# Moving one output projection inside the forget attention of a two-layer hybrid block, with its own place for the forget rows

## The chip, the cores and the metric

The kernel runs on one core of a Trainium2 chip. A core has a matrix engine (PE, TensorE) with its weight loads (PEld), a vector engine (DVE), a scalar engine (ACT), GpSimd (POOL) and a queue engine (SP); each works through its own instructions in order and waits on semaphores for the others. The metric is the time of one execution in device microseconds, here the median of three runs.

## The reference

Two layers (DEPTH = 2) of a mixer with three kinds of attention run on 512 rows of width 1024, then one layer of another mixer with a recurrent unit, a dilated attention and a feed-forward part. The change lies in the first two layers. All three kinds of a layer share one input projection and one output projection:

```
p = rms_norm(x) @ w_in
ya = diff_attention(qa, ka, va) * silu(ga)
yb = stick_breaking_attention(qs, ks, vs) * silu(gs)
yc = forgetting_attention(qf, kf, vf, cum_log_f) * silu(gf)
y  = concatenate([ya, yb, yc]) @ w_out
x  = x + rms_norm(y)
```

`diff` (4 heads of two maps), `sb` ("sticks", 8 heads) and `fox` ("forget", 8 heads) each give 512 of the 1536 columns that `w_out` takes, so the output projection is a sum of three products of 512x512 by 512x1024. The forget attention is a causal softmax over 512 keys with a decay term added to the scores, so its rows must be divided by their sums.

## The kernel before

Each float32 product is done in three passes: every operand is split into a high and a low part, and three matmuls (high-high, high-low, low-high) are added in the bank. Weights stream in blocks of 256x512 through a ring of four; ACT makes the high part (L886), POOL the low part (L610). A block is 24 matmuls of 128x512: four tiles (one bank each, banks 0 to 3), two chunks, three passes (L627 to L632; L630 to L632 where the rows are the fixed operand).

`plan` writes one list of steps by hand, STEPS, and every engine walks it in order. Dense work and attention are interleaved by `weave`: it takes segments (dense steps, upto) and spreads a segment's blocks, cut into halves of two tiles (twelve matmuls, a "half block" below), evenly over the attention's half steps up to the number given. A half step is `("att", l, kind, n, part)`; `n` counts the units of one pair of heads and one row tile (16 units, four to a pair of heads, widths 512, 384, 256, 128), and `part` is 0 or 1. "Step n" below is unit n's number. The work in it is pipelined over steps:

- part 0 of step n: PE makes both maps' scores of unit n (L732 to L741), then transposes the first map of unit n-1 (L754). ACT copies these transposes as high part (L1056) and takes the exponentials of unit n (L1038); DVE takes the maxima of unit n (L1411) and then subtracts for the low part of the transposes (L1451).
- part 1: PE transposes the second map of unit n-1; ACT copies, DVE subtracts, and then takes the inverse of the sums of unit n (L1431).

Both maps' transposes go to one bank (BT), so the next transposition waits until DVE has subtracted. When the four units of a pair are turned, PE multiplies with the values (L784, L785) in bank BO, one map in part 1 of steps 4, 8, 12, 16, the other in part 0 of steps 5, 9, 13, 17; ACT and DVE gather the result (L1078, L1478). `row_factors` (L796) spreads the inverses by a matmul, in steps 6, 10, 14 and 17 for pairs 0 to 3; DVE then divides (L1484) and, at the steps of HEADS_AT, multiplies with the gate and splits (L1492, L1495), with ACT's copy between (L1094). The pair is then ready for the output projection, whose blocks wait for the pairs that they read.

The list `parts` sets the dense work beside an attention of kind ki > 0: first the output projection of the kind before (four blocks, `output`) and the second half of the query and key projection (four blocks), over 15 half steps; then the gate's projection (four blocks) up to HEADS_AT[kind][0]; then what the next kind needs. Forget is the last kind, so nothing follows its gate. When a projection ends there is a `drain` step: for queries and keys ACT writes six copies for each two banks (L1000, L1003) and DVE four low parts (L1355, L1359); for the gate ACT loads a table, takes four silu and loads the table back (L967, L990); for an output projection DVE adds four banks to y_acc (L1321). The drain stands in the list behind the block that ended it, and each engine does its part there, ahead of what the list has next.

`keep_busy` (L675) puts four matmuls that nobody reads into steps 13 to 17 of forget, once in each part. y_hl holds an attention's rows, high and low; all kinds use it in turn, which is why ACT waits ahead of a kind's first rows until the output projection of the kind before has read it (`y_half`).

## Time and profile before

| what | us |
|---|---|
| median of 3 runs | 2011.23 |
| the runs | 2008.16 to 2012.11 |
| the profiled execution | 2006.07 |
| its span | 2004.3 |
| PE busy | 1909.6 (95%) |
| ACT busy | 906.0 (45%) |
| DVE busy | 792.4 (40%) |
| POOL busy | 662.9 (33%) |
| mean granted TensorE clock | 0.99 |

PE is busy nearly all the time and 83% of the chain that ended last is PE's. A busy share counts filler as work and does not tell at which clock it ran, so the stage that the change touches is read from the timeline: when each instruction started, how long it took, and how long its engine was idle before it and for whom. The profiled execution is 5 us shorter than the median.

### The profile page before, as it was taken

The numbers are of one execution on the slowest core, as the hardware profiler recorded it, in microseconds if no ns is written. First come the engines' busy times: TensorE is split into PE (matmuls) and PEld (weight loads), VectorE is DVE, ScalarE is ACT, GpSimd is POOL, SyncE is SP. The second block draws the span as 40 slices with busy tenths as digits, with TensorE's granted clock in tenths as the row PEclk, the third lists the DMA queues.
The fourth block names the chain that finished last, engine by engine and source line by source line (L and its number), as shares of the span: only waits on it lengthen the run. The fifth ranks groups of instructions, "written<-read, shape, count | busy, mean of one in ns | idle before, by whom it ended". The sixth has DMA issues, their size and how long they took to land.

```text
span 2004.3 us, 25066 instructions
## 1 busy us (share of the span) xinstructions
PE 1909.6 (95%) x9319; PEld 1549.0 (77%) x9319; DVE 792.4 (40%) x1338; ACT 906.0 (45%) x1775; POOL 662.9 (33%) x278
## 2 busy tenths in 40 slices
PE   8998999988999899999799999999999999999998
PEld 6887777876788777787576788888788878888886
DVE  3434655454543565554546672010350431111002
ACT  4555565453465556544453732333453343233222
POOL 2422323321233223322123453443203433444442
PEclk9998999999999999999999999999999999999999
DMA  4221221211322121221132222222102423322332
GB/s 152 85 74 43 74 73 64 74 64 63 116 80 68 53 74 64 74 74 53 61 139 74 85 95 100 88 85 95 63 1 74 137 75 100 99 95 95 97 101 86
DMA packets 44569, 163.76 MB, mean 82 GB/s; under 512 B 6192, under 2 KB 6448, under 8 KB 43824
## 3 DMA queue, kind: packets, MB, share of 16 engines
q1 hardware_dynamic: 42640, 148.65, 22.6%
q10 hardware_dynamic: 1824, 13.63, 1.8%
q8 instruction: 75, 1.23, 0.2%
q14 instruction: 30, 0.25, 0.0%
HBM read 155.97 MB, written 6.29 MB: 81 GB/s over the span
## 4 chain that ended last, share of the span: by engine, by line
PE 83%; DVE 8%; ACT 5%; issue 3%; DMA 0%; POOL 0%; DVEq 0%; ACTq 0%; POOLq 0%; SPq 0%
PE bank L627 12%; PE bank L629 12%; PE bank L628 12%; PE bank L630 10%; PE bank L632 10%; PE bank L631 10%; PE bank L754 2%; PE bank L771 2%; ACT q_dup L1000 2%; PE bank L732 1%; PE bank L733 1%; PE bank L730 1%; DVE y_tok L1385 1%; PE bank L718 1%; PE bank L785 1%
## 5 line engine op out<-in xcount | busy, mean ns | idle before, releaser
L610 POOL TENSOR_TENSOR w_hl<-w_raw,w_hl 128x1024 fp32r<-128x1024 f32 x274 | 662.7, 2423 | 1317.0 <-ACT w_hl L886 1316.5
L886 ACT ACTIVATE w_hl<-w_raw 128x1024 fp32r<-128x1024 f32 x274 | 288.1, 1058 | 330.2 <-DMA w_raw<-wstream 329.6
L627 PE MATMUL bank<-act_hl,w_hl 128*128 128x512 f32 x1056 | 426.6, 404 | 7.0 <-DVE q_low L1355 4.1
L629 PE MATMUL bank<-act_hl,w_hl 128*128 128x512 f32 x1056 | 414.1, 392 | 0.0
L628 PE MATMUL bank<-act_hl,w_hl 128*128 128x512 f32 x1056 | 413.4, 392 | 0.0
L630 PE MATMUL bank<-w_hl,act_hl 128*128 128x512 f32 x672 | 265.2, 395 | 7.2 <-DVE q_low L1355 4.1
L632 PE MATMUL bank<-w_hl,act_hl 128*128 128x512 f32 x672 | 261.9, 390 | 0.0
L631 PE MATMUL bank<-w_hl,act_hl 128*128 128x512 f32 x672 | 261.7, 389 | 0.0
L627 PEld LDWEIGHTS bank<-act_hl,w_hl 128*128 128x128 f32 x1056 | 200.0, 189 | 50.5 <-issue 7.5
L629 PEld LDWEIGHTS bank<-act_hl,w_hl 128*128 128x128 f32 x1056 | 199.4, 189 | 43.5
L628 PEld LDWEIGHTS bank<-act_hl,w_hl 128*128 128x128 f32 x1056 | 200.2, 190 | 40.0 <-issue 1.9
L630 PEld LDWEIGHTS bank<-w_hl,act_hl 128*128 128x128 f32 x672 | 126.2, 188 | 34.9 <-issue 5.9
L632 PEld LDWEIGHTS bank<-w_hl,act_hl 128*128 128x128 f32 x672 | 126.1, 188 | 26.7
L631 PEld LDWEIGHTS bank<-w_hl,act_hl 128*128 128x128 f32 x672 | 126.3, 188 | 25.0
L1056 ACT ACTIVATE pt_hl<-bank 128x512 fp32r<-128x512 f32 (+3 forms) x128 | 56.0, 437 | 198.1 <-PE bank L754 197.6
L1451 DVE TENSOR_TENSOR pt_hl<-bank,pt_hl 128x512 fp32r<-128x512 f32 (+3 forms) x128 | 62.5, 488 | 161.5 <-ACT pt_hl L1056 161.3
L754 PE MATMUL bank<-ident,probs 128*128 128x128 f32 x508 | 89.4, 279 | 23.9 <-DVE pt_hl L1451 23.7
L1411 DVE TENSOR_REDUCE nmax<-bank 128x1 f32<-128x512 f32 (+3 forms) x128 | 60.0, 487 | 97.5 <-PE bank L741 94.5
L1341 DVE TENSOR_TENSOR probs<-bank,probs 128x512 f32<-128x512 f32 x22 | 15.1, 687 | 186.4 <-PE bank L629 186.4
L754 PEld LDWEIGHTS bank<-ident,probs 128*128 128x128 f32 x508 | 59.8, 143 | 36.8 <-DVE pt_hl L1451 29.4
L1038 ACT ACTIVATE probs<-bank,nmax 128x256 f32<-128x256 f32 (+3 forms) x144 | 73.3, 515 | 19.3 <-DVE nmax L1411 18.5
L1383 DVE TENSOR_TENSOR y_tok<-probs,rope 128x256 f32<-128x256 f32 x10 | 4.3, 425 | 196.0 <-ACT probs L956 196.0
(220 smaller groups left out, 2877.7 us busy)
## 6 DMA issues: line engine op xcount, KB each, us to landing
w_raw<-wstream SPq DMA_DIRECT2D x274, 512.0 KB, 3.5
x_spill<-x_res ACTq DMA_DIRECT2D x2, 2048.0 KB, 7.2
x_res<-x_spill ACTq DMA_DIRECT2D x2, 2048.0 KB, 8.0
x_res<-x SPq DMA_DIRECT2D x4, 512.0 KB, 5.2
g_post<-post_gains ACTq DMA_DIRECT2D x4, 512.0 KB, 3.6
x_res<-x ACTq DMA_DIRECT2D x1, 2048.0 KB, 9.4
out<-x_res SPq DMA_DIRECT2D x4, 512.0 KB, 2.6
probs<-w_gates ACTq DMA_DIRECT2D x1, 1024.0 KB, 9.5
```

The costliest lines, as they stand in the source:

```text
L610: nc.gpsimd.tensor_tensor(w_hl[:, slot, 1].rearrange("p c n -> p (c n)"), w_raw[:, slot, :], w_hl[:, slot, 0].rearrange("p c n -> p (c n)" ...
L627: pe.matmul(out_ap, wh, ah, start=start, stop=False)
L628: pe.matmul(out_ap, wh, al, start=False, stop=False)
L629: return pe.matmul(out_ap, wl, ah, start=False, stop=stop)
L630: pe.matmul(out_ap, ah, wh, start=start, stop=False)
L631: pe.matmul(out_ap, ah, wl, start=False, stop=False)
L632: return pe.matmul(out_ap, al, wh, start=False, stop=stop)
L754: tr = pe.transpose(to[:, kb * P:(kb + 1) * P], probs[:, p_slot(kind, n, a), kb * P:(kb + 1) * P], ident[:, :])
L886: nc.scalar.activation(w_hl[:, b % RING, 0].rearrange("p c n -> p (c n)"), w_raw[:, b % RING, :], ACT.Copy).then_inc(s_high_done, 1)
L1038: nc.scalar.activation(ps if in_bank else row, ps, ACT.Exp, bias=nmax[:, par, b:b + 1], accum_out=sums[:, par, a:a + 1])\
L1411: nc.vector.tensor_reduce(nmax[:, par, a:a + 1], ps[:, 0:nb * P], AX.X, ALU.max, negate=True)\
L1451: nc.vector.tensor_tensor(turned_part(1, a, i), ps.rearrange("p (k q) -> p k q", q=P), turned_part(0, a, i).bitcast(f32), ALU.subtract).th ...
```

## The change

In both layers the output projection of sticks leaves the front of the forget attention's dense work and goes to its end: three of its four blocks are spread over the half steps behind the gate, and the last block with its drain (`left`) comes after the attention, ahead of forget's own output projection. The 15 half steps at the front now have the four blocks of the query and key projection alone. For this sticks' rows must stay in y_hl, so forget has rows of its own, y_fox and raw_fox, at the address of q_dup, the queries, whose pair has been read by then. The first gated rows of forget move from steps 12 and 13 to 13 and 14, and with them the end of the gate's projection. The filler matmuls of forget go. The inverses of a unit are kept as two columns (rinv_fox), and a new DVE step, `widen`, copies those of a pair at once to rinv_wide, which has four places instead of eight.

```diff
-HEADS_AT = {"diff": (10, 13, 16, 18), "sb": (11, 12, 14, 17), "fox": (12, 13, 15, 17), "dil": (8, 13, 17, 18)}
+HEADS_AT = {"diff": (10, 13, 16, 18), "sb": (11, 12, 14, 17), "fox": (13, 14, 15, 17), "dil": (8, 13, 17, 18)}
...
+            left = []
             if ki == 0:
                 parts = [(project("g", l, 0) + project("v", l, 1), done)]
+            elif ki == 1:
+                parts = [(output(l, 0) + project("qk", l, 1, 1), 15), (project("g", l, 1), done)]
             else:
-                parts = [(output(l, ki - 1) + project("qk", l, ki, 1), 15), (project("g", l, ki), done)]
-            ahead = project("qk", l, ki + 1, 0) if more else []
+                parts = [(project("qk", l, 2, 1), 15), (project("g", l, 2), done)]
+                *ahead, block, drain = output(l, 1)
+                left = [block, drain]
+            if more:
+                ahead = project("qk", l, ki + 1, 0)
             parts.append((ahead + (project("v", l, 2) if ki == 1 else []), 2 * ATT_STEPS[kind]))
             steps += weave(parts, attention(l, kind))
         steps.append(("xback", l))
-        steps += tile_by_tile(output(l, len(KINDS) - 1))
+        steps += left + tile_by_tile(output(l, len(KINDS) - 1))
...
     q_dup = at("q_dup", [P, 4, 2, S], f32r)
+    y_fox = at("y_fox", [P, 4, 2, S], f32r, cursor[0] - 4 * 2 * S * 4)
+    raw_fox = at("raw_fox", [P, 4, 2, S], f32, cursor[0] - 4 * 2 * S * 4)
...
-    rinv_wide = at("rinv_wide", [P, 8, 2, HD], f32)
+    rinv_fox = at("rinv_fox", [P, 2, 4, 2], f32)
+    rinv_wide = at("rinv_wide", [P, 4, 2, HD], f32)
...
-                pe.wait_ge(s_inverse, (l * 4 + p + 1) * TT)
+                pe.wait_ge(s_inverse, l * 4 + p + 1)
...
-                        if kind == "fox" and 13 <= n < 18:
-                            keep_busy(("dense", group("g", l=l, kind=kind)["index"], 0), 4)
...
-                if p == 0 and a == 0:
+                if p == 0 and a == 0 and kind == "sb":
                     act.wait_ge(s_block_used, o_end(l, kind))
...
                 if kind == "fox":
-                    nc.vector.reciprocal(rinv_wide[:, n % 8], sums[:, par, 0:2].unsqueeze(2).broadcast_to([P, 2, HD]))\
-                        .then_inc(s_inverse, 1)
+                    link(nc.vector.reciprocal(rinv_fox[:, n // 4 % 2, n % 4, :], sums[:, par, 0:2]))
                     return
...
+            def widen(l, p):
+
+                nc.vector.tensor_copy(rinv_wide[:, :, :, :], rinv_fox[:, p % 2].unsqueeze(3).broadcast_to([P, 4, 2, HD]))\
+                    .then_inc(s_inverse, 1)
...
+                        if kind == "fox":
+                            for p, a in pair_at(n, 1):
+                                widen(l, p)
```

On ACT, around the drain of the second query and key projection of forget in layer 0 (q_dup and k_hl are its copies, pt_hl a copy of transposes, probs the exponentials of a unit, w_hl the high part of a weight block), the order before is

```order
L1056 ACTIVATE pt_hl<-bank 128x3x128
L1038 ACTIVATE probs,sums<-bank,nmax 128x256 x2
L886 ACTIVATE w_hl<-w_raw 128x1024
L1056 ACTIVATE pt_hl<-bank 128x384
L1000 ACTIVATE q_dup<-bank 64x512 x4
L1003 ACTIVATE k_hl<-bank 64x512 x2
L1000 ACTIVATE q_dup<-bank 64x512 x4
L1003 ACTIVATE k_hl<-bank 64x512 x2
L1056 ACTIVATE pt_hl<-bank 128x2x128
L1038 ACTIVATE probs,sums<-bank,nmax 128x128 x2
```

and now

```order
L1069 ACTIVATE pt_hl<-bank 128x3x128
L1051 ACTIVATE probs,sums<-bank,nmax 128x256 x2
L1013 ACTIVATE q_dup<-bank 64x512 x4
L1016 ACTIVATE k_hl<-bank 64x512 x2
L1013 ACTIVATE q_dup<-bank 64x512 x4
L1016 ACTIVATE k_hl<-bank 64x512 x2
L1069 ACTIVATE pt_hl<-bank 128x384
L1069 ACTIVATE pt_hl<-bank 128x2x128
L1051 ACTIVATE probs,sums<-bank,nmax 128x128 x2
L899 ACTIVATE w_hl<-w_raw 128x1024
```

The four rows of the drain stood between the copy 128x384 (second map of unit 5) and the copy 128x2x128 (first map of unit 6); now they stand ahead of both, right behind the exponentials of unit 6.

On PE, at the last transposes of layer 0's forget attention (L754 before, L771 after; w_hl with y_hl is a block of sticks' output, mask_b the filler, vhl the values), the order before is

```order
L754 MATMUL bank<-ident,probs 128x128 x2
L675 MATMUL bank<-mask_b 128x512 x4
L754 MATMUL bank<-ident,probs 128x128 x2
L675 MATMUL bank<-mask_b 128x512 x4
L754 MATMUL bank<-ident,probs 128x128
L675 MATMUL bank<-mask_b 128x512 x4
L754 MATMUL bank<-ident,probs 128x128
L784 MATMUL bank<-pt_hl,vhl 128x512
L785 MATMUL bank<-pt_hl,vhl 128x512
```

and now

```order
L649 MATMUL bank<-w_hl,y_hl 128x512
L647 MATMUL bank<-w_hl,y_hl 128x512
L648 MATMUL bank<-w_hl,y_hl 128x512
L649 MATMUL bank<-w_hl,y_hl 128x512
L771 MATMUL bank<-ident,probs 128x128 x2
L801 MATMUL bank<-pt_hl,vhl 128x512
L802 MATMUL bank<-pt_hl,vhl 128x512
L801 MATMUL bank<-pt_hl,vhl 128x384
```

The filler between the single transpositions is gone; a half block of sticks' output ends where the second one stood, and the transposes of both maps of unit 15 now follow each other without work between them.

On DVE, in steps 14 to 16 of layer 0 (nmax the maxima, pt_hl the subtraction for the transposes, y_tmp and y_hl or y_fox the gated rows, y_raw or raw_fox the division, y_acc the additions of sticks' output), the order before is

```order
L1411 TENSOR_REDUCE nmax<-bank 128x1 x2
L1451 TENSOR_TENSOR pt_hl<-bank,pt_hl 128x3x128
L1451 TENSOR_TENSOR pt_hl<-bank,pt_hl 128x384
L1431 RECIPROCAL rinv_wide<-sums 128x128
L1484 TENSOR_TENSOR y_raw<-bank,y_raw 128x512
L1411 TENSOR_REDUCE nmax<-bank 128x1 x2
L1451 TENSOR_TENSOR pt_hl<-bank,pt_hl 128x2x128
L1451 TENSOR_TENSOR pt_hl<-bank,pt_hl 128x256
L1431 RECIPROCAL rinv_wide<-sums 128x128
L1492 TENSOR_TENSOR y_tmp<-y_raw,gate 128x512
L1495 TENSOR_TENSOR y_hl<-y_tmp,y_hl 128x512
L1451 TENSOR_TENSOR pt_hl<-bank,pt_hl 128x128 x2
```

and now

```order
L1444 RECIPROCAL rinv_fox<-sums 128x2
L1510 TENSOR_TENSOR y_tmp<-raw_fox,gate 128x512
L1513 TENSOR_TENSOR y_fox<-y_tmp,y_fox 128x512
L1502 TENSOR_TENSOR raw_fox<-bank,raw_fox 128x512
L1424 TENSOR_REDUCE nmax<-bank 128x1 x2
L1463 TENSOR_TENSOR pt_hl<-bank,pt_hl 128x2x128
L1334 TENSOR_TENSOR y_acc<-bank,y_acc 128x512 x4
L1463 TENSOR_TENSOR pt_hl<-bank,pt_hl 128x256
L1444 RECIPROCAL rinv_fox<-sums 128x2
L1510 TENSOR_TENSOR y_tmp<-raw_fox,gate 128x512
L1513 TENSOR_TENSOR y_fox<-y_tmp,y_fox 128x512
L1463 TENSOR_TENSOR pt_hl<-bank,pt_hl 128x128 x2
```

The reciprocals are 128x2, the gated rows of pair 1 and the division of pair 2 come nearer to the end, and four additions to y_acc stand ahead of the subtraction for the second map of unit 14.

## Rows read from the trace of the kernel before

**Rows 1.** The page's first view: busy time, share of the span, instructions.

```profile
PE 1909.6 (95%) x9319; PEld 1549.0 (77%) x9319; DVE 792.4 (40%) x1338; ACT 906.0 (45%) x1775; POOL 662.9 (33%) x278
```

**Rows 2.** Windows around drain and end; columns as the second line names them.

```profile
core 0: us, PE busy (x) PEld busy (x) DVE busy (x) ACT busy (x) POOL busy (x), PEclk, DMA share, GB/s
440.00:500.00 60.00, 49.91 (x257) 36.93 (x256) 28.82 (x52) 27.42 (x65) 7.15 (x3) 0.94 0.19 66
905.00:945.00 40.00, 35.71 (x176) 28.96 (x175) 18.88 (x32) 19.96 (x44) 9.86 (x5) 0.91 0.16 53
945.00:1006.00 61.00, 50.80 (x270) 37.90 (x269) 30.80 (x54) 28.13 (x66) 7.17 (x3) 0.97 0.19 68
```

**Rows 3.** Timeline of PE, layer 0: start us, us, instruction, [idle before, releaser].

```profile
351.03 0.39 PE L630 MATMUL bank<-w_hl,y_hl 128*128 128x512 f32 x1
...
365.16 0.47 PE L630 MATMUL bank<-w_hl,y_hl 128*128 128x512 f32 x1
...
368.01 0.60 PE L754 MATMUL bank<-ident,probs 128*128 128x128 f32 x4
...
399.32 0.60 PE L754 MATMUL bank<-ident,probs 128*128 128x128 f32 x4
...
418.95 0.44 PE L754 MATMUL bank<-ident,probs 128*128 128x128 f32 x2 [3.65 <-DVE pt_hl L1451]
...
421.99 0.39 PE L732 MATMUL bank<-k_hl,q_dup 128*128 128x512 f32 x1
...
458.13 1.03 PE L675 MATMUL bank<-mask_b 128*128 128x512 bf16 x4
...
466.49 1.03 PE L675 MATMUL bank<-mask_b 128*128 128x512 bf16 x4
...
469.88 0.33 PE L754 MATMUL bank<-ident,probs 128*128 128x128 f32 x1 [2.35 <-DVE pt_hl L1451]
...
486.54 0.47 PE L630 MATMUL bank<-w_hl,y_hl 128*128 128x512 f32 x1
```

**Rows 4.** Waits of PE in the stage of layer 0: us in total, times, longest.

```profile
PE bank L754 <- DVE pt_hl L1451: 12.0, 6, 3.7
PE bank L784 <- DVEq L1479: 0.9, 1, 0.9
PE bank L627 <- DVE q_low L1355: 0.6, 1, 0.6
PE bank L796 <- DVEq L1479: 0.6, 1, 0.6
```

**Rows 5.** Timeline of ACT, layer 0.

```profile
399.95 0.60 ACT L1056 ACTIVATE pt_hl<-bank 128x512 fp32r<-128x512 f32 x1 [1.80 <-PE bank L754]
...
408.33 2.40 ACT L1000 ACTIVATE q_dup<-bank 64x512 fp32r<-64x512 f32 x4
...
415.62 0.38 ACT L1056 ACTIVATE pt_hl<-bank 128x256 fp32r<-128x256 f32 x1
```

**Rows 6.** Timeline of DVE, layer 0.

```profile
400.58 0.69 DVE L1451 TENSOR_TENSOR pt_hl<-bank,pt_hl 128x512 fp32r<-128x512 f32 x1 [3.77 <-ACT pt_hl L1056]
...
415.82 1.39 DVE L1359 TENSOR_TENSOR k_hl<-bank,k_hl 64x512 fp32r<-64x512 f32 x2
```

**Rows 7.** Timeline of PE, layer 1, behind the drain.

```profile
923.62 0.69 PE L754 MATMUL bank<-ident,probs 128*128 128x128 f32 x2 [3.64 <-DVE pt_hl L1451]
923.96 0.77 PE L627 MATMUL bank<-act_hl,w_hl 128*128 128x512 f32 x1
...
929.20 0.39 PE L732 MATMUL bank<-k_hl,q_dup 128*128 128x512 f32 x1
```

**Rows 8.** Groups of DVE by line and shape: busy us, mean ns, idle before.

```profile
L1431 DVE RECIPROCAL rinv_wide<-sums 128x128 f32<-128x128 f32 x32 | 30.3, 945 | 3.3 <-ACT probs L1038 1.8 <-DVE y_raw L1478 1.3 <-issue 0.2
...
L1434 DVE RECIPROCAL rinv<-sums 128x2 f32<-128x2 f32 x32 | 5.3, 166 | 41.4 <-ACT bank L1038 41.4
```

More of the change, by code:

```diff
@@ L503, in p_slot, with y_of, raw_of @@
         return (n % 2) * (3 if kind == "dil" else 2) + a
+    def y_of(kind):
+        return y_fox if kind == "fox" else y_hl
+    def raw_of(kind):
+        return raw_fox if kind == "fox" else y_raw
     def operand(g):
-        if g["tag"] == "o" or (g["tag"] == "mix" and g["which"] == 1):
+        if g["tag"] == "o":
+            return y_of(g["kind"])
+        if g["tag"] == "mix" and g["which"] == 1:
             return y_hl
@@ L792, in row_factors @@
                 to = bank_of(("R", l, kind, p))
-                pe.wait_ge(s_inverse, (l * 4 + p + 1) * TT)
+                pe.wait_ge(s_inverse, l * 4 + p + 1)
                 for n in range(4 * p, 4 * p + TT):
                     i = row_tile(kind, n)
-                    mm = pe.matmul(to[:, i * P:(i + 1) * P], rinv_wide[:, n % 8].rearrange("p a d -> p (a d)"), ident[:, :],
+                    mm = pe.matmul(to[:, i * P:(i + 1) * P], rinv_wide[:, n % 4].rearrange("p a d -> p (a d)"), ident[:, :],
                                    start=True, stop=True)
@@ L857, in _ @@
                     else:
-                        if kind == "fox" and 13 <= n < 18:
-                            keep_busy(("dense", group("g", l=l, kind=kind)["index"], 0), 4)
                         if 0 <= n - 1 < 16:
@@ L1077, in y_half @@
                 rows, other = (slice(a * HD, (a + 1) * HD) for a in (a, 1 - a))
-                nc.scalar.activation(y_raw[rows, p, 1, :], bank[BO][other, :], ACT.Copy).then_inc(s_y_half, 1)
+                nc.scalar.activation(raw_of(kind)[rows, p, 1, :], bank[BO][other, :], ACT.Copy).then_inc(s_y_half, 1)
             def heads(l, kind, p):
@@ L1093, in heads @@
                     act.wait_ge(s_block_used, o_end(l, kind))
-                nc.scalar.activation(y_hl[:, p, 0, :], src, ACT.Copy).then_inc(s_y_high, 1)
+                nc.scalar.activation(y_of(kind)[:, p, 0, :], src, ACT.Copy).then_inc(s_y_high, 1)
             def lru(part, c):
@@ L1476, in y_whole @@
                 dve.wait_ge(s_y_half, MARKS["y_half", (l, kind, p, a)])
-                raw = y_raw[rows, p, 1, :]
+                raw = raw_of(kind)[rows, p, 1, :]
                 link(nc.vector.tensor_tensor(raw, bank[BO][rows, :], raw, ALU.add))
                 dve.sem_inc(freed(("O", l, kind, p, a)), 1)
+            def widen(l, p):
+                nc.vector.tensor_copy(rinv_wide[:, :, :, :], rinv_fox[:, p % 2].unsqueeze(3).broadcast_to([P, 4, 2, HD]))\
+                    .then_inc(s_inverse, 1)
             def y_divided(l, kind, p):
                 dve.wait_ge(*full(("R", l, kind, p)))
-                link(nc.vector.tensor_tensor(y_raw[:, p, 1, :], bank_of(("R", l, kind, p))[:, :], y_raw[:, p, 1, :], ALU.mult))
+                raw = raw_of(kind)[:, p, 1, :]
+                link(nc.vector.tensor_tensor(raw, bank_of(("R", l, kind, p))[:, :], raw, ALU.mult))
                 dve.sem_inc(freed(("R", l, kind, p)), 1)
@@ L1491, in gated @@
                         dve.wait_ge(*done_tile)
-                nc.vector.tensor_tensor(y_tmp[:, :], y_raw[:, p, 1, :], gate[:, p, :], ALU.mult).then_inc(s_gated, 1)
+                nc.vector.tensor_tensor(y_tmp[:, :], raw_of(kind)[:, p, 1, :], gate[:, p, :], ALU.mult).then_inc(s_gated, 1)
                 dve.wait_ge(s_gated, MARKS["gated", (l, kind, p)])
                 dve.wait_ge(s_y_high, MARKS["y_high", (l, kind, p)])
-                nc.vector.tensor_tensor(y_hl[:, p, 1, :], y_tmp[:, :], y_hl[:, p, 0, :].bitcast(f32), ALU.subtract)\
+                nc.vector.tensor_tensor(y_of(kind)[:, p, 1, :], y_tmp[:, :], y_of(kind)[:, p, 0, :].bitcast(f32), ALU.subtract)\
                     .then_inc(s_y_low, 1)
```

## The prediction

> **What bounds the kernel now.** The page comes first: TensorE (PE) is busy 95% of the span [rows 1], so only a stretch in which PE waits, idles at half clock or runs work that nobody reads can pay. The change touches one stage, which occurs once per layer: the forget attention, from its first output-projection matmul of sticks to the first output-projection matmul on its own rows, 351.03 to 486.54 in layer 0 [rows 3], 135.5 us. The timeline by engine is read for that stage, then the waits of PE in it, then the granted clock.
>
> Two regions stand out. Up to 421.99 (scores of step 8) each half step of the attention has a half block of dense work beside it: twelve matmuls, 365.16 to 368.01, 2.85 us [rows 3], and PE stops only at one place, the drain of the second query and key projection (3.65 us before 418.95 [rows 3]). From step 11 on there is no dense work left. There PE runs filler (a group of four takes 458.13 to 458.99, 0.87 us [rows 3]; ten groups make 8.7) and still waits. All labelled waits of the stage are 12.0 + 0.9 + 0.6 + 0.6 = 14.1 us [rows 4]; 4.3 of them (the 3.65 and the 0.6 of L627) belong to the drain, 9.8, in seven waits, to the end.
>
> A label is shorter than the loss: the four filler matmuls that start at 466.49 end their issue about 0.87 later, at 467.36, and PE starts again at 469.88 [rows 3], 2.5 us against a label of 2.35. With 0.2 for each of nine waits and four smaller gaps of 0.2 without a label, the loss is 4.7 at the drain and 12.0 in the end. The granted clock adds to it: 0.94 over 60 us at the end of layer 0, 0.91 over 40 us around the drain of layer 1, 0.97 over 61 us at its end [rows 2], that is up to 3.6, 3.6 and 1.8 us of full-speed time.
>
> **The change, part by part.** I walk PE's new order by hand with durations of the rows and split at the scores of step 8.
>
> *First part, 351.03 to the scores of step 8.* Eight half blocks (sticks' output, four blocks) leave it: 8 x 2.85 = 22.8 us off. What then shows is the latency beside which they ran. The transposes of both maps share one bank. With four tiles PE starts at 399.32, ScalarE (ACT) copies from 399.95, VectorE (DVE) subtracts from 400.58 for 0.69 [rows 3, 5, 6], so the bank comes back 2.05 us after the start; with three tiles about 1.7, with two 1.35 (estimates, the same chain with shorter copies). The eight half blocks of the projection that stay now stand between the two halves of a step only; between the second map's transposes and the next step's first there are the scores alone, 0.8 to 1.6 us. So in steps 2, 3 and 6 PE waits 0.8, 0.7 and 0.8, and 0.55 ahead of the row factors of pair 0: 2.9 us together.
>
> The drain is the large one. ACT needs 7.3 us for it (408.33 to 415.62 [rows 5]), DVE ends 8.9 after ACT began (415.82 + 1.39 = 417.21 [rows 5, 6]). Before, the drain began on ACT after the copy for step 6's second transposes, and one more transposition and one gate half block were ready for PE. In the new order it stands between the exponentials of step 6 and the copy of the second map of step 5. Take the first transposes of step 6 as zero: PE does transposes 0.25, waits 0.55, row factors 0.8, half block 2.8, transposes 0.25, scores 0.8 and is out of work at 5.4. ACT ends its exponentials at 2.8, so DVE ends the drain at 11.7 and the subtraction that frees the bank at 12.2. PE stands still 6.8 us where it lost 4.7. The clock: an idle 3.64 in layer 1 left the next half block at 923.96 to 929.20, 5.24 us instead of 2.85 [rows 7], while 3.65 in layer 0 was followed by full speed [rows 3]. With twice the gap I charge 2.4 in both layers; layer 1 pays that already. First part: -22.8 + (2.9 + 6.8 - 4.7) + 2.4 = -15.4 us in layer 0, and -17.8 in layer 1.
>
> *Second part.* Eight half blocks come in, +22.8; six lie in steps 12 to 16, two are the block left for after the attention. The filler goes, -8.7. The waits go from 12.0 to what I walk as 10.0: 0.7 in step 11; 1.8 where ACT drains the gate with its two table loads (2.36 labelled in the old place); 0.8 and 0.55 in step 14 (bank and row factors, as above); 0.3, 0.7 and 1.5 in steps 14 and 15, where DVE finishes gated rows, the division of pair 2 and the four additions of sticks' first output half (0.6 each) ahead of the subtraction that PE waits for; 2.0 in step 16 behind the third gated rows; 1.65 at the last row factors. The bounds: 4, if DVE's queue keeps pace everywhere except at the last one; 16, if the old 12.0 all stay and the additions (2.4) and a later drain are added. I take 10, near to the old row, because most of the half blocks stand before the first transposes of a step and DVE's work piles up behind the second.
>
> The inverses are in that walk: sixteen reciprocals of 0.945 a layer become sixteen of 128x2, which this kernel does elsewhere in 0.166 [rows 8], and four copies of 128x512 at 0.7 or less: 15.1 down to 5.5 us of DVE work. In the first part they lay beside half blocks and were worth nothing; in steps 12 to 15 about 0.8 each stood in the way of the next subtraction or maximum, and this is why my 10.0 is not above 12.0. Keeping the forget rows in the queries' place takes a wait of ACT away that was long met, and the queries of a pair are read before its rows are written: nothing.
>
> The clock in the second part: of the 3.6 us lost there in layer 0 and the 1.8 in layer 1 [rows 2] I take 3.0 and 1.5 off, as dense work covers those steps; nothing and all of it are the ends. Second part: +22.8 - 8.7 - 2.0 - 3.0 = +9.1 in layer 0, +10.6 in layer 1.
>
> *Sum.* Layer 0: -15.4 + 9.1 = -6.3; layer 1: -17.8 + 10.6 = -7.2; together -13.5 us. The profiled execution took 2006.07 us with a span of 2004.3, and is 5 us under the median of the runs shown, 2011.23; taken off that, 1998. Nothing behind the stage changes: the weights are asked for two blocks ahead as before, DVE adds the last half of sticks' output while PE starts on the forget rows.
>
> A rule that speaks against the change: taking the filler out. The measured side is above: 3.64 us of idling halved the speed in layer 1 and 3.65 did not in layer 0. The Trainium skill, page "TensorE: Matmul & The Clock Gate", section "Part 1: The HAM clock gate (the "warmup" mystery)", says that the throttled state is the default, that activity releases it, and that where the transition falls varies from run to run. The two layers agree with that. By this rule alone both layers would pay at the drain, which is what the sum has, and any of the later waits of 1.5 to 2 could pay again; rival three is this.
>
> **The rivals.**
> 1. The latency is better hidden than I walk: the early waits (2.9) vanish, the clock holds at the drain (2.4) and the end waits are 7 rather than 10: 8.3 less a layer, 16.6 in all, 1981. For it: 3.65 without a drop. Against it: the drain's chain on ACT is 7.3 long whatever PE does.
> 2. The end fills nothing: the 12.0 of waits stay, 4 more come by DVE's additions and the clock losses stay too: +6 and +3 (layer 1 +6 and +1.5), so layer 0 gives +2.7 and layer 1 +0.3 of change, 2014, and 2009 if two thirds of it hold: no change.
> 3. On the other side: the half clock, no longer fed by filler. If the end of the attention runs at it from the gate's drain to the end, six half blocks cost 2.4 more each, 14.4, and the scores, transposes and value products of those steps (about 15 us) as much again; the 10 us of waits swallow some of this 29, about 20 remain: +13 instead of -7 in each layer, 2037. It decides from a granted clock below about 0.75 over those 40 us; the old 0.94 and 0.97, with less real work there, speak against it, as does the one slow half block that was enough to bring speed back by 929.20 [rows 7].
> That the change does not do what it says I leave out: the orders show it.
>
> **How the numbers follow.** Forecast 0.62, rival 1 0.18, rival 2 0.14, rival 3 0.06. The forecast's own range is 1991 to 2004 (3 us a layer on either side). The 8-in-10 range, 1986 to 2008, takes in most of rival 1 and the half of rival 2 and leaves out rival 3. Faster by over 0.2% (4 us, about what a measurement of this kernel can tell): the forecast but for its edge, rival 1 and a little of rival 2, 0.83. Within: 0.10. Slower: 0.07.
>
> **What the profile after would show.** The first part should last about 55.5 us in both layers (before 71.0 in layer 0), with one PE wait of 6 to 7.5 us on DVE's subtraction behind the drain, ahead of the first transposes of step 7, and a half block of over 4 us after it. The second part should last about 73 us with no filler (64.6 before), waits there of 8 to 12 us, the longest near 2 and at the transposes of steps 11 and 15 and the last row factors. The reciprocals should read about 0.17 us. I am wrong if PE's drain wait stays under 4.5, if the waits of the second part pass 14, or if the granted clock there is under 0.85.

## The result, and the profile after

| | before | after |
|---|---|---|
| median, us (4 runs each) | 2009.74 | 1998.01 |
| the profiled execution, us | 2006.07 | 1998.55 |
| its span, us | 2004.3 | 1996.7 |
| forget stage, layer 0 and layer 1, us | 135.51, 136.52 | 131.53, 131.38 |

The ratio of the runs is 0.994, with a 95% interval of 0.9923 to 0.9956: faster, by 9 to 15 us. In the two profiled executions the span fell by 7.6 us and the two stages together by 9.1.

Here are the windows of the stage after, cut where the prediction cuts it (first dense matmul, scores of step 8, first matmul on forget's own rows); first layer 0, then layer 1. The columns are those of [rows 2]: start and end, length, busy time of each engine, then the granted clock.

```profile
351.58:407.38 55.80, 47.63 (x247) 38.77 (x246) 25.85 (x55) 30.91 (x69) 11.92 (x5) 0.94 0.15 48
407.38:483.11 75.73, 66.52 (x347) 54.15 (x346) 36.58 (x69) 33.97 (x74) 16.34 (x7) 0.98 0.18 59
853.36:908.98 55.62, 47.72 (x247) 38.85 (x246) 25.85 (x55) 30.91 (x69) 11.91 (x5) 0.94 0.15 48
908.98:984.74 75.76, 66.59 (x347) 54.08 (x346) 36.62 (x69) 33.98 (x74) 16.34 (x7) 0.98 0.19 61
```

The first part lasts 55.8 and 55.6 us, where 55.5 was predicted (before, 70.96 between the marks of [rows 3] and 73.50 in layer 1). The second part lasts 75.7 and 75.8, where 73 was predicted (before 64.55 and 63.02).

The waits of PE in layer 0, first part and then second part, answer to [rows 4] (total us, times, longest):

```profile
PE bank L771 <- DVE pt_hl L1463: 7.9, 4, 6.5
PE bank L813 <- DVEq L1491: 0.2, 1, 0.2
...
PE bank L771 <- DVE pt_hl L1463: 7.1, 6, 2.0
PE bank L813 <- DVEq L1491: 1.7, 2, 1.5
PE bank L647 <- DVE y_acc L1334: 0.3, 1, 0.3
PE bank L801 <- DVEq L1491: 0.2, 1, 0.2
```

In the first part one wait is nearly everything: 6.5 of 8.1 us. The second part has 9.3 us in ten small waits, where before it had 9.8 in seven. On PE's timeline the places are these; each row's bracket is the idle time before it and who ended it.

```profile
399.12 0.69 PE L771 MATMUL bank<-ident,probs 128*128 128x128 f32 x2 [6.51 <-DVE pt_hl L1463]
399.46 0.78 PE L644 MATMUL bank<-act_hl,w_hl 128*128 128x512 f32 x1
...
404.42 0.38 PE L771 MATMUL bank<-ident,probs 128*128 128x128 f32 x2
...
462.31 0.44 PE L771 MATMUL bank<-ident,probs 128*128 128x128 f32 x2 [1.99 <-DVE pt_hl L1463]
...
468.00 0.33 PE L771 MATMUL bank<-ident,probs 128*128 128x128 f32 x1 [1.92 <-DVE pt_hl L1463]
...
469.80 0.74 PE L647 MATMUL bank<-w_hl,y_hl 128*128 128x512 f32 x1
...
476.64 1.16 PE L813 MATMUL bank<-ident,rinv_wide 128*128 128x128 f32 x8 [1.46 <-DVEq L1491]
```

Behind the 6.51 the half block takes 4.96 us (399.46 to 404.42) instead of 2.85; its first ten matmuls read 0.63 to 0.78 instead of 0.39, and each starts about 0.43 us behind the one before it instead of 0.23. This is what "half clock" means below. A second stretch of that kind follows the wait of 1.92: the value products are slow from 468.81, the dense matmuls from 469.80 to 472.4. Layer 1 has the same two (6.25, and 1.88 with slow matmuls from 971.35).

What PE waits for in the long gap stands on ACT's and DVE's timelines (DVE's rows answer to [rows 6], ACT's to [rows 5]):

```profile
389.60 2.39 ACT L1013 ACTIVATE q_dup<-bank 64x512 fp32r<-64x512 f32 x4
...
396.87 0.49 ACT L1069 ACTIVATE pt_hl<-bank 128x384 fp32r<-128x384 f32 x1
```

```profile
397.09 1.39 DVE L1372 TENSOR_TENSOR k_hl<-bank,k_hl 64x512 fp32r<-64x512 f32 x2
398.51 0.56 DVE L1463 TENSOR_TENSOR pt_hl<-bank,pt_hl 128x384 fp32r<-128x384 f32 x1
```

ACT starts the drain at 389.60 and makes the copy that PE needs at 396.87, 7.3 us later, as the order said; DVE's subtraction at 398.51 gives the bank back. The inverses answer to [rows 8] (group, then busy us, mean ns, idle before):

```profile
L1495 DVE COPY rinv_wide<-rinv_fox 128x512 f32<-128x512 f32 x8 | 7.6, 953 | 0.2
...
L1444 DVE RECIPROCAL rinv_fox<-sums 128x2 f32<-128x2 f32 x32 | 5.0, 158 | 4.7 <-ACT probs L1051 3.4 <-DVE raw_fox L1490 1.3
```

One thing in the second part the prediction has no term for. With the moved blocks the low parts of their weights (POOL, L627) now fall into the end of the attention too. The last 40 us of layer 0's stage, before and then after, show POOL at 0.00 and at 6.79 us:

```profile
446.50:486.50 40.00, 29.91 (x159) 20.15 (x158) 21.39 (x40) 17.42 (x45) 0.00 (x0) 0.91 0.04 14
...
443.10:483.10 40.00, 32.71 (x166) 26.70 (x166) 21.98 (x38) 14.08 (x31) 6.79 (x3) 0.96 0.17 58
```

One of these splits stands beside the gated multiplication of pair 1, which takes 1.93 us instead of the 0.69 of pair 0:

```profile
456.18 2.38 POOL L627 TENSOR_TENSOR w_hl<-w_raw,w_hl 128x1024 fp32r<-128x1024 f32 x1 [13.24 <-ACT w_hl L899]
```

```profile
451.43 0.69 DVE L1510 TENSOR_TENSOR y_tmp<-raw_fox,gate 128x512 f32<-128x512 f32 x1
...
457.18 1.93 DVE L1510 TENSOR_TENSOR y_tmp<-raw_fox,gate 128x512 f32<-128x512 f32 x1
...
461.84 0.41 DVE L1463 TENSOR_TENSOR pt_hl<-bank,pt_hl 128x256 fp32r<-128x256 f32 x1
```

It ends at 459.11, 0.55 us behind the end of POOL's split. From there to the subtraction at 461.84 DVE stands still once, 0.77 us for ACT's copy of the same rows, and PE waits 1.99 us for that subtraction. The widening copy behaves alike: 0.43 us alone, 1.71 and 1.23 beside a split (412.88, 468.88), so its mean of 953 ns stands for neither.

### The profile page after: what moved, and what is told of

The parts are those of the page before. It is cut to its first block, busy times and chain, and to the rows that moved or that the text cites. A ratio compares the mean times of both kernels' runs of the same rounds, so it can differ in the third digit from the quotient of the medians.

```text
span 1996.7 us, 24926 instructions
## 1 busy us (share of the span) xinstructions
PE 1897.4 (95%) x9233; PEld 1546.8 (77%) x9239; DVE 778.3 (39%) x1346; ACT 906.2 (45%) x1775; POOL 661.8 (33%) x278
## 4 chain that ended last, share of the span: by engine, by line
PE 82%; DVE 9%; ACT 6%; issue 3%; DMA 0%; POOL 0%; DVEq 0%; ACTq 0%; POOLq 0%; SPq 0%
PE bank L644 12%; PE bank L646 12%; PE bank L645 12%; PE bank L647 10%; PE bank L649 10%; PE bank L648 10%; PE bank L771 2%; PE bank L788 2%; ACT q_dup L1013 2%; PE bank L749 1%; PE bank L747 1%; PE bank L750 1%; DVE y_tok L1398 1%; PE bank L735 1%; PE bank L708 1%
## 5 line engine op out<-in xcount | busy, mean ns | idle before, releaser
L627 POOL TENSOR_TENSOR w_hl<-w_raw,w_hl 128x1024 fp32r<-128x1024 f32 x274 | 661.6, 2419 | 1310.6 <-ACT w_hl L899 1310.0
L771 PE MATMUL bank<-ident,probs 128*128 128x128 f32 x508 | 89.6, 279 | 29.7 <-DVE pt_hl L1463 29.7
L771 PEld LDWEIGHTS bank<-ident,probs 128*128 128x128 f32 x508 | 59.3, 142 | 40.7 <-DVE pt_hl L1463 34.2
```

The lines of the kernel that those rows point to most:

```text
L627: nc.gpsimd.tensor_tensor(w_hl[:, slot, 1].rearrange("p c n -> p (c n)"), w_raw[:, slot, :], w_hl[:, slot, 0].rearrange("p c n -> p (c n)" ...
L771: tr = pe.transpose(to[:, kb * P:(kb + 1) * P], probs[:, p_slot(kind, n, a), kb * P:(kb + 1) * P], ident[:, :])
```

## The experiments

All times are medians with the ratio to the kernel before on the same chip and its 95% interval. Stage lengths are taken between the same marks as above.

**The measure: the changed kernel again.**

> The changed kernel once more, as the measure for the runs beside it on the same chip. My account expects the ratio to the kernel before near 0.994 again (about 12 us), a first part of the forget stage of 55.6 to 55.8 us and a second part of 75.7 in both layers, with the 6.3 to 6.5 us wait behind the drain. The rival to all that follows, that the readings of single places scatter from one execution to the next, expects the waits of 1.9 us and more or the stretches at half clock to move by a microsecond or two; the half clock behind the 1.9 us wait before the last scores of layer 0, absent in layer 1, is the place to look.

Measured: 1998.94 us, ratio 0.9954 (0.9939 to 0.9969). Stage 131.7 and 131.5, second parts 75.74 and 75.74, drain waits 6.54 and 6.26. The half clock behind the 1.88 us wait is there in both layers, 469.67 to 472.3 and 971.35 to 974.0. It is in layer 1 of the first execution too, which the expectation had overlooked; nothing here scatters by a microsecond between these two executions.

**The inverses, put back.**

```diff
-                    link(nc.vector.reciprocal(rinv_fox[:, n // 4 % 2, n % 4, :], sums[:, par, 0:2]))
+                    nc.vector.reciprocal(rinv_wide[:, n % 8], sums[:, par, 0:2].unsqueeze(2).broadcast_to([P, 2, HD]))\
+                        .then_inc(s_inverse, 1)
...
-                            for p, a in pair_at(n, 1):
-                                widen(l, p)
```

> The changed kernel with the old inverses: sixteen reciprocals of 128x128 a layer at 0.945 us, no widening copies. My theory (about 0.8 us each in the way of the next subtraction in steps 12 to 15, nothing in the first part): the second part of the stage grows by 2 to 4 us a layer, the program by 4 to 8, while the first part stays at 55.6 to 55.8. Rival: the reciprocals run beside PE's work in the second part too, and both parts stay within 0.5 us, the program within 2. A second rival: the first part now shows its latency, with its half steps no longer covered, so the reciprocals cost there too, about 0.3 to 0.8 us in each of steps 2 to 7.

Measured: 2000.22 us, ratio 0.9964 (0.9951 to 0.9977). The stage takes 132.6 in both layers: from scores 0 to scores 8 53.5 instead of 52.9 to 53.3, the second part 76.4 instead of 75.7. So the narrow inverses are worth 2.1 us here by the stages, less than the theory, and 1.3 by the medians, where the two intervals overlap. Three waits are longer: the drain's is 7.03, that at the second map of unit 15 is 2.50 instead of 1.88, and there is a new one of 0.45 in step 14. The wait of 1.99 in step 15 stays (1.98): there POOL's split holds DVE in either case, and the multiplication, which starts later behind the wide reciprocal, takes 1.25 us instead of 1.93. The move alone, with the old inverses, is faster than the kernel before.

**The inverses alone, in the kernel before** (the same edit the other way round).

> The kernel before with the new inverses alone (128x2 and one widening copy a pair), everything else in its old place. The prediction counts about 0.8 us in each of steps 12 to 15 and nothing in the first part: 3 us a layer, 4 to 6 in all. Going back to wide inverses in the changed kernel cost 1.0 to 1.2 us a layer in the profile (0.3 to 0.5 in the first part, 0.7 in the second), so the rival, that an inverse stands in PE's way at one or two places only, expects 0 to 3 us in all here, with the wait of 2.35 us ahead of the last map of unit 14 shorter by 0.6.

Measured: 2001.33 us, ratio 0.9956 (0.9941 to 0.997). Scores 0 to 8 take 65.5 and 68.0, as before; the second part falls to 61.3 and 61.6. The stages lose 4.7 us, within the theory's 4 to 6, though 3.2 of it in layer 0 and 1.5 in layer 1, where more of the second part now runs at half clock (granted 0.94, before 0.97). The wait of 2.35 (it stands ahead of the second map of unit 13, not of unit 14) is 1.75 as the rival says; but the ones of 1.99 and 0.83 are shorter by 0.6 too (1.39 and 0.22), and the labelled waits of layer 0 fall from 9.8 to 8.3 in all. The medians differ by 9.1, more than the stages do; the last experiment takes that up. Against the 6.8 that the stages lose by the move alone the sum would be 11.5, and both together give 9.1: the two edits shorten some of the same waits.

**The filler taken out of the kernel before.**

```diff
-                        if kind == "fox" and 13 <= n < 18:
-                            keep_busy(("dense", group("g", l=l, kind=kind)["index"], 0), 4)
```

(both places.)

> The kernel before without its ten groups of filler matmuls a layer. The sum of the prediction books 8.7 us a layer for them, as if they stood on the path. Theory now, since the second part came out 2 us a layer longer than predicted: most of the filler lies in waits that would be there anyway, so the second part of the stage gets shorter by 2 to 4 us a layer only (64.6 to about 61), labelled waits there grow by 4 to 6, and the program gains 4 to 8 us. Rival one, the bookkeeping as it stood: 8.7 a layer, 17 us in all. Rival two, the clock: without filler the granted clock over the end of the stage falls below 0.85 and the program is not faster or slower.

Measured: 2015.26 us, ratio 1.0034 (1.0021 to 1.0046), slower by 8 us. The windows of layer 0:

```profile
353.68:424.65 70.97, 66.66 (x344) 54.60 (x342) 37.01 (x62) 34.72 (x73) 20.86 (x9) 1.00 0.19 67
424.65:491.28 66.63, 49.34 (x251) 39.80 (x250) 31.40 (x56) 28.62 (x68) 7.89 (x4) 0.82 0.09 32
```

and PE's waits in the second of them:

```profile
PE bank L754 <- DVE pt_hl L1447: 12.4, 8, 3.2
PE bank L784 <- DVEq L1475: 3.2, 2, 1.8
PE bank L796 <- DVEq L1475: 1.7, 2, 1.5
```

The waits go from 9.8 to 17.3, so 7.5 of the 8.7 us of filler had lain in them, and the granted clock falls to 0.82. The second part is 2.1 us longer in layer 0 and 2.5 in layer 1. The stage's end also hands its clock on: forget's own output projection starts at half clock, and the rest of this execution, outside the two stages, is 5.5 and 7.2 us longer than in the two profiles of the kernel before.

```profile
481.31 0.48 PE L754 MATMUL bank<-ident,probs 128*128 128x128 f32 x1 [2.71 <-DVE pt_hl L1447]
481.44 0.77 PE L784 MATMUL bank<-pt_hl,vhl 128*128 128x512 f32 x1
...
491.28 0.77 PE L630 MATMUL bank<-w_hl,y_hl 128*128 128x512 f32 x1
```

Over the last 40 us the granted clock is 0.70, where it was 0.91 with filler:

```profile
451.28:491.28 40.00, 22.71 (x105) 17.77 (x105) 20.03 (x37) 15.32 (x41) 0.00 (x0) 0.70 0.04 14
```

Rival two holds; the filler by itself was a gain.

**Filler in the drain's gap of the changed kernel.**

```diff
+                        if kind == "fox" and n == 7:
+                            keep_busy(("dense", group("qk", l=l, kind=kind, m=1)["index"], 0), 24)
```

> The changed kernel with 24 filler matmuls of 128x512 (about 5.3 us at full speed) put into the gap behind the drain, ahead of the first transposes of step 7. It parts the idle time from the clock that follows it. Theory: the gap stays what ACT and DVE need, PE merely fills it, and the half block behind it takes 2.85 instead of 5.0 us, so the first part of the stage goes from 55.7 to about 53.4 and the program gains 4 to 5 us. Rival one: the filler itself ends later than the gap, and the gain is eaten (0, or 1 us slower a layer). Rival two: the half block is slow for another reason than the clock and stays at 5 us: no change.

Measured: 1992.77 us, ratio 0.9923 (0.9908 to 0.9937), 6 us faster than the changed kernel on the same chip. The gap and what follows it in layer 0:

```profile
395.84 4.48 PE L692 MATMUL bank<-mask_b 128*128 128x512 bf16 x20 [1.12 <-DVE q_low L1370]
...
401.26 0.44 PE L771 MATMUL bank<-ident,probs 128*128 128x128 f32 x2 [0.30 <-DVE pt_hl L1465]
401.46 0.48 PE L644 MATMUL bank<-act_hl,w_hl 128*128 128x512 f32 x1
...
404.30 0.38 PE L771 MATMUL bank<-ident,probs 128*128 128x128 f32 x2
```

The half block takes 2.84 us. The first part goes to 53.6 and 53.3, that is 2.2 and 2.3 less: the price of the clock by itself. The second part also loses 1.1 in each layer, which no theory expected: there the slow stretch now comes earlier, from 464.2 to 467.4, ahead of the wait and not behind it, and the wait shrinks from 1.92 to 0.76. The stretch costs PE about 1.6 us at either place (from the wait of 1.99 to the next one PE works 5.4 us instead of 3.8, and behind that one 5.6 instead of 7.2). Ahead of the wait 1.2 of the 1.6 come out of the wait.

**The drain in two parts.** The drain step takes a list of tiles; (0, 1) is drained behind the block's first half, (2, 3) behind its second, each behind the attention's half step.

```diff
+                rest[k:k + 1] = [("drain", gi, (2, 3))]
+                rest.insert(k - 1, ("drain", gi, (0, 1)))
...
-                for j in range(4):
+                for j in tiles:
```

> The changed kernel with the drain of the second query and key projection in two parts: its first two tiles are drained behind the block's first half, the other two behind its second half, each part behind the attention's half step. Theory (the 6.5 us gap is the drain standing in one piece between the exponentials and the copy that PE waits for): no gap above 4 us, the first half of the drain runs beside the last half block, the first part of the stage goes from 55.7 to 51 to 53 us and the program gains 5 to 8. If the half clock behind it goes too, 2 us a layer of that are the clock's. Rival: ACT's total for the drain, 7.3 us, is in the way whatever the order, the gaps merely part (two of about 3 us), and the gain is 0 to 2 us.

Measured: 1990.89 us, ratio 0.9905 (0.989 to 0.9919). In layer 0:

```profile
393.47 0.55 PE L783 MATMUL bank<-ident,probs 128*128 128x128 f32 x3 [1.90 <-DVE pt_hl L1475]
...
401.49 0.44 PE L783 MATMUL bank<-ident,probs 128*128 128x128 f32 x2 [2.09 <-DVE pt_hl L1475]
```

The gap of 6.5 has become 1.9 and 2.1 (1.9 and 1.5 in layer 1), not two of 3; the first part is 52.9 in both layers, 2.8 less. The theory holds: the last half block (388.55 to 391.4) runs beside ACT's first half of the drain (386.71 to 390.34).

**Half of the projection stays in front.**

```diff
-                parts = [(project("qk", l, 2, 1), 15), (project("g", l, 2), done)]
-                *ahead, block, drain = output(l, 1)
-                left = [block, drain]
+                front, back = halves(l, 1)
+                parts = [(front + project("qk", l, 2, 1), 15), (project("g", l, 2), done)]
+                ahead = back()
```

> The changed kernel with only the second half of sticks' output projection moved to the end: two of its blocks stay in front of the query and key projection, two go behind the gate, none stays behind the attention. Theory (where the work stands decides by the gaps it covers; the front has one gap of 6.5 us with 2.2 us of half clock behind it and 2.9 us of small waits, the end has 9 us): the small waits of the first part go, the gap at the drain goes back towards 3.6, and the end, with two blocks fewer, loses 2 to 4 us; 0 to 4 us faster in all. Rival one: the end without dense work falls to half clock, as it did in the old order without filler, and the kernel is 3 to 8 us slower. Rival two: the places are worth the same, within 2 us.

Measured: 2001.65 us, ratio 0.9954 (0.9941 to 0.9967), the changed kernel's own ratio: rival two. The theory's gap did not shrink (6.09 in both layers), and the reason is on ACT: the drain stands right behind the exponentials of a unit (their last row ends at 402.02) and ahead of the copy at 409.19, as in the changed kernel. Forget's own output projection begins at half clock (485.14, 0.77 for its first matmul), which is rival one in part: the two stages are 0.9 us shorter than the changed kernel's, the rest of the execution 4.7 us longer.

**All four blocks spread behind the gate.**

```diff
-                *ahead, block, drain = output(l, 1)
-                left = [block, drain]
+                ahead = output(l, 1)
```

> The changed kernel with all four blocks of sticks' output spread over the half steps behind the gate, none kept for after the attention. Theory: the block now behind the attention covers little (one wait of 1.5 us ahead of the last row factors stands before it), and in the last steps it would fill the waits of 1.9 us and keep the clock: the second part goes from 75.7 to 72 to 74 us, 3 to 7 us in all. Rival: DVE's four additions of the second half (0.6 us each) now fall ahead of the last gated rows, forget's own output projection starts with a wait of 2 to 3 us, and the result is 0 or up to 3 us slower.

Measured: 1992.74 us, ratio 0.9917 (0.9903 to 0.993). The window and the waits of the second part, layer 0:

```profile
408.62:479.08 70.46, 64.42 (x347) 52.48 (x346) 35.92 (x67) 32.40 (x72) 16.74 (x7) 1.00 0.19 60
```

```profile
PE bank L770 <- DVE pt_hl L1462: 2.9, 4, 1.3
PE bank L800 <- DVEq L1490: 1.7, 2, 1.4
PE bank L812 <- DVEq L1490: 1.5, 1, 1.5
```

It is 5.3 us shorter in both layers, more than the theory said. The block that stood behind the attention costs 5.6 us there (477.55 to 483.11 after the change); spread, it takes 3.2 us out of the waits (9.3 to 6.1), and the slow stretch is gone (clock 1.00). The additions of the rival delay nothing: no wait stands ahead of forget's own projection. The profiled execution was the fastest of its five, 1986.85; two later kernels with the same edit, profiled near their medians, have second parts of 70.4 to 71.2.

**Both winning edits together.**

> Both edits that won apart: the drain in two parts, and all four blocks of sticks' output spread behind the gate. They lie in different parts of the stage (scores 0 to 8 were 2.7 to 2.9 us a layer shorter with the first, the stretch behind them 5.3 us with the second). Theory: they add up, the stage falls by about 8 us a layer against the changed kernel, to 123 to 124 us, and the ratio to the kernel before is near 0.987 to 0.988. Rival: the gain of the first is given back, since its three blocks behind the gate now find the gate's weights or the ring of weight blocks not ready sooner; the ratio stays at 0.990 to 0.991.

Measured: 1982.98 us, ratio 0.9865 (0.985 to 0.988): faster than both kernels, and the best of the study. First parts 52.9 and 52.9, second parts 70.5 and 71.2, stage 123.4 and 124.1; the gains add up.

**The same with a little filler.**

```diff
+                        if kind == "fox" and n == 6:
+                            keep_busy(("dense", group("qk", l=l, kind=kind, m=1)["index"], 0), 6)
```

> The same with six filler matmuls of 128x512 (1.4 us) ahead of the second transposes of unit 5, where 1.9 us of idling stay behind the first part of the split drain and the next half block ran 2 to 3.6 us at half clock. Theory of the clock: the half block behind it is at full speed and 1 to 2 us a layer go, 2 to 4 in all against the kernel without this filler. Rival: the filler waits for the drained bank, starts late and ends behind the gap, so that it costs 0.5 to 1 us a layer and gains at most as much: no difference within 1 us.

Measured: 1989.48 us, ratio 0.9898 (0.9883 to 0.9912): slower than without, by more than the rival said. In layer 0:

```profile
394.10 0.55 PE L782 MATMUL bank<-ident,probs 128*128 128x128 f32 x3 [0.59 <-DVE pt_hl L1476]
...
402.12 0.69 PE L782 MATMUL bank<-ident,probs 128*128 128x128 f32 x2 [3.11 <-DVE pt_hl L1476]
402.46 0.77 PE L655 MATMUL bank<-act_hl,w_hl 128*128 128x512 f32 x1
```

The filler fills its gap (1.92 to 0.59), and the half block behind it is fast. But PE is then out of work earlier ahead of the second part of the drain: that gap grows from 1.98 to 3.11, and the slow stretch comes there, over a whole half block. The first parts take 55.4 and 55.5 us instead of 52.9. The end of this stage also drops, in both layers: forget's own projection begins with matmuls of 0.77 and 0.63. Without this filler it does so in layer 1 alone, and why is not shown.

**Filler in the whole gap, and four blocks spread.**

> All four blocks spread behind the gate, and the drain left in one piece, with 24 filler matmuls in its gap. If the gap is bounded by ACT and DVE and the filler only keeps the clock, scores 0 to 8 take 50.6 to 50.9 us as they did with the filler alone (split: 50.2), and the end 70.5 as with the four blocks spread: the ratio is near 0.988 to 0.990, 1 to 2 us above the kernel with the split drain. Rival: ahead of a fuller end the filler's speed has nothing to give, and the ratio stays at 0.9917.

Measured: 1984.98 us, ratio 0.9874 (0.9858 to 0.9889); first parts 53.6 and 53.3, second parts 70.4 and 70.4. It is the one kernel with no slow stretch in either stage, and within the intervals it is as fast as the split drain: here 24 matmuls that nobody reads are worth as much as the other order.

**The kernel before, profiled again.**

> The kernel before, unchanged, profiled a second time. The one profile of it that there is ran in 2006.07 us, some 4 us under the medians of 2007.5 to 2011.2, and the edits that were timed against it gained 4 us more by the medians than by that profile (narrow inverses alone: 4.7 us in the stage by the profile, 9.1 by the medians). Theory: the profiled execution was one with little half clock; a second one, nearer to the median, has the same waits (3.65, 2.36, 2.35, 1.99 us, within 0.1) but longer stretches at half clock behind them, so the stage takes 1 to 3 us more in one layer or both and the rest of the excess lies outside the stage. Rival: the stage takes 135.5 and 136.5 us again within 0.5, and the scatter of the runs comes from elsewhere.

Measured: 2009.98 us, ratio 1.0006 (0.9996 to 1.0016); the profiled execution took 2009.88, its span 2008.1. The drain in layer 0:

```profile
419.09 0.69 PE L754 MATMUL bank<-ident,probs 128*128 128x128 f32 x2 [3.65 <-DVE pt_hl L1451]
419.43 0.78 PE L627 MATMUL bank<-act_hl,w_hl 128*128 128x512 f32 x1
```

The wait of 3.65 is that of [rows 3], but this time half clock follows it, from 419.43 to 424.5. The stage takes 136.5 and 137.7, 2.2 us more together. So the theory holds for a part: 2.2 of the 3.8 us between the two spans are in the stages, the other 1.6 outside. But the half clock does not only grow, it moves: in layer 0 the first part is 2.5 longer and the second 1.6 shorter, in layer 1 the second is 1.3 longer. The long waits repeat within 0.03; small ones do not: the 0.76 at 455.43 is 1.44 here, and here the slow matmuls that stood ahead of it (451.2 to 454.3) are missing. They had cost about 1.5 us, of which that wait gave back 0.7. Against this second profile the inverses alone take 6.8 us off the two stages, not 4.7.

## Why the prediction was right, and which terms were not

The time, 1998, is met to 0.01 us of the median, and that is luck; the terms are not as good as that. The sum was -13.5, the stages of the two profiled executions differ by -9.1, and the medians of four runs by -11.7. The direction, the places and most of the mechanisms were right; the second part's size was not, and one of its waits has a cause that the walk left out.

*First part: right.* -15.2 and -17.9 us against -15.4 and -17.8. The small waits are 0.50, 0.41, 0.51 and 0.24 (2.9 with their issue time were walked), the drain's 6.51 and 6.25 (6.8), the clock behind it 2.1 (2.4; 2.2 and 2.3 when filler took it away). All three are a little smaller, and so is what leaves: the eight half blocks took 22.4 us, not 22.8. The way of the bank was read as 2.05 us; its rows add up to 1.95 (400.58 + 0.69 - 399.32), and after the change PE's next transposition comes 2.02 behind (448.29 to 450.31). That the drain in one piece ahead of the copy makes the gap is shown from two sides: the drain in two parts takes 2.8 us off, and with filler in the same gap the transposes still come 7.5 us behind the scores of step 7 (391.60 to 399.12, and 393.71 to 401.26 with filler). The rule of the Trainium skill that was weighed there (page "TensorE: Matmul & The Clock Gate", section "Part 1: The HAM clock gate (the "warmup" mystery)"), that where the transition falls varies from run to run, agrees with the second profile of the kernel before: after 3.65 us of idling layer 0 kept full speed in one execution and ran at half in the other. The page says it of the release of the clock; what differed here is whether it fell.

*Second part: mis-sized, by 2.1 us a layer* (+11.2 and +12.7 against +9.1 and +10.6). The failed terms are two. "The waits go from 12.0 to 10.0": by their labels they went from 9.8 to 9.3, and from 10.0 to 9.1 in layer 1. The smaller ones were walked too long (0.41, 1.34, 0.51, 0.23 for 0.7, 1.8, 0.8, 0.55), the ones behind DVE's queue too short (0.92, 1.99 and 0.25, together 3.2, for 0.3, 0.7 and 1.5). The longest of them has a cause that was put at nothing: POOL's split beside the gated multiplication holds DVE 1.24 us longer, and without that the 1.99 would be about 0.75 (an estimate: the rows between follow each other in DVE's queue). "3.0 and 1.5 of clock": the windows give 1.7 in layer 0 (0.95 of 64.55 us to 0.98 of 75.73) and 0.4 in layer 1, since the wait of 1.9 us in step 16 still has half clock behind it. The two together are 2.8 and 2.2 too good, near the miss. How they share it is known to about half a microsecond only, for the labels leave out the issue time that the walk counted with each wait. The windows of before that these shares come from, layer 0 and layer 1:

```profile
421.99:486.54 64.55, 54.45 (x292) 40.52 (x290) 31.40 (x56) 28.61 (x68) 7.88 (x4) 0.95 0.10 33
...
929.20:992.22 63.02, 52.82 (x291) 39.37 (x290) 31.37 (x56) 28.60 (x68) 7.20 (x3) 0.97 0.11 34
```

The clock's column (0.95, 0.97) times the length is all that there was to win back in the stage, 3.2 and 1.9 us; the windows of [rows 2] reach past its end. Behind the change 0.98 of a longer stretch is left.

*The filler.* -8.7 was right in the sum only because the waits of the new order were walked afresh. As a price of the edit it was wrong: taken out with nothing in its place it gives +2.1 and +2.5 us and 8 in all. What the change gains in the second part is that 22.8 us of real work cost 11 to 13, for they stand where filler stood; the waits hardly shrink.

*The inverses.* "About 0.8 in each of steps 12 to 15, nothing in the first part" has the place right for the old order (scores 0 to 8 unchanged) and the size too large: 0.6 for each wait, 4.7 us in all by the first profile where four times 0.8 in two layers make 6.4. In the new order it is 2.1, of which 0.7 are in the first part, in the drain's wait. The copy that widens takes 0.43 where POOL is idle and 1.2 to 1.7 where it is not, against 0.7 or less.

*The base.* The sum was worked out from one execution of 2006.07 us and taken off a median of 2011.23. That execution was one with little half clock (layer 0 had none behind its drain). Against the second profile the stages fall by 11.3, and in the runs of the first experiment the kernels differ by 8.6. So a sum 4.4 too large was set against a base 5.2 above its execution, and the two cancelled by luck. How much of the scatter between runs lies outside the stage is not settled by two profiles.

*The rivals.* The first (1981) fails at the drain. The second is right that the old waits stay (9.8 to 9.3) and in layer 1 nearly right on the clock; the 4 us more for DVE's additions did not come (0.25). The third, half clock without filler, is real in the kernel that has no filler and no work there: 0.70 over the last 40 us, under the 0.75 that the prediction named, and 8 us. The moved blocks prevent it (0.96), and not the narrow inverses: with the old ones put back the second part still has 0.98.

## What to carry to other kernels

Before a block of real work is moved, list the gaps of the stage that it leaves and of the one it enters, and put it beside them half by half: the block kept for after the attention cost 5.6 us there and 0.3 when it was spread. Ask also what the block's weights bring along on the other engines: here POOL's split came to stand beside a multiplication that PE waits for. A drain cut to the halves of its block lets work run beside it, and was worth as much as filler in its gap. Take the base for a predicted difference from the same execution as the terms, and a second profile of it if the clock fell in some layer and not in another.

## What the runs showed of the hardware

- Filler matmuls that nobody reads gained time where they kept the clock (8 us in the kernel before; 6 in the changed one) and lost it where they only moved the gap: six of them turned gaps of 1.92 and 1.98 into 0.59 and 3.11, and the kernel was 6.5 us slower.
- The same gap of 3.6 to 3.7 us at the drain was followed by half clock in five of eight cases (four traces of the old order, two layers), while all ten of 6.1 to 7.0 us were followed by it. Waits of 1.9 to 2.0 us were followed by it at some places too.
- A slow stretch ahead of a wait is partly paid out of the wait: of about 1.6 us the wait gave back 1.2 at one place (0.76 instead of 1.92), of about 1.5 it gave back 0.7 at another (0.76 instead of 1.44). Behind the wait the whole 1.6 us were lost.
- Two DVE operations between SBUF tiles were held up while POOL's split of a weight block (2.4 us) ran. Around the stages of all 14 traces the gated multiplication took 0.62 to 0.69 us alone; each that met a split ended 0.53 to 0.56 us behind the split's end and took up to 2.20. The widening copy: 0.41 to 0.43 alone, and ended 0.28 or 0.29 behind it. DVE's gathering from a bank beside a split was not longer (0.68 us).
